# Another norm of x, another order of VectorE's work in the head, and VectorE in Pool's place for the split tiles

### What is the reference?

```python
mod = silu(c) @ W_ada + b_ada            # 1024 -> 6 * 1024
shift1, scale1, gate1, shift2, scale2, gate2 = split(mod, 6)
h = rms_norm(x, g_pre_mix) * (1.0 + scale1) + shift1      # x: 512 x 1024
q_lat, kv_lat, k_rope, z, xbc, dt, gate_a, gate_b = split(h @ W_in)
A  = mla_attention(q_lat, kv_lat, k_rope, ...) @ W_oA     # 8 heads, causal
Bo = mamba2_mixer(z, xbc, dt, ...) @ W_oB     # conv of 4 taps, chunked scan, 8 groups
mix = (sigmoid(gate_a) * A + sigmoid(gate_b) * Bo) @ W_out
x = x + gate1 * rms_norm(mix, g_post_mix)
h2 = rms_norm(x, g_pre_mlp) * (1.0 + scale2) + shift2
x = x + gate2 * rms_norm(square(relu(h2 @ W1)) @ W2, g_post_mlp)
```

### Which lines change?

The squares of x, each in a buffer of its own, are multiplied by a full matrix of ones, which leaves their sum in every row; ScalarE takes the root and VectorE the reciprocal, in place of the one-column products, Pool's power and a replication by PE. Tiles of x are multiplied by x_inv one tile ahead, and ScalarE applies gain and shift. The first W_ada sums (tiles 0 and 8) stand in front of the norm. Pool masks the seam before the rounding, in one tile in place of two. The kv results leave PSUM by ScalarE and VectorE in turn, their squares are taken afterwards. The work on dt, k_rope and the latents is cut into steps (kd, dts, kr, lat) at later places, the attention steps move back by one to three blocks, the later W_ada sums become steps behind the convolutions from block 7 on, and each of them is made at its step. All rests of split tiles are made by VectorE. The transfers of the constants and the row of parameters change places in the queue.

```diff
-    order = [("crep",), ("rmsx",), ("rep_x",)]
+    order = [("crep",), ("rmsx",)]
...
-    ahead = {0: [("pre",) + BLOCKS[HEAD]], 1: [("pre",) + BLOCKS[HEAD + 1]]}
-    links = {2: [("mm", "ql", 0, 0, 2), ("ev", "ql", 0), ("kd",)],
-             3: [("fold", "ql", 0), ("dt_own",)], 4: [("qrms",), ("dt_sum",)], 5: [("qrep",), ("lat_t",)],
-             6: [("uq",), ("seg",)], 7: [("uq_t",)], 8: [("uk",), ("qr_t",), ("kr_t",)], 9: [("sc",)]}
-    links |= {11 + kb: [("turn_p", kb)] for kb in range(TB)} | {15: [("pv",)], 16: [("uv",)]}
-    c_steps = {3: ("cc", 0), 9: ("cc", 1)}
+    ql = [("mm", "ql", 0, 0, 2), ("ev", "ql", 0)]
+    before = {0: [("pre",) + BLOCKS[HEAD], ("kd",)], 1: [("pre",) + BLOCKS[HEAD + 1]], 2: [("cc", 0), ("dts",)],
+              3: [("cc_t", 0), ("fold", "ql", 0)], 4: [("dt_sum",), ("seg",)], 5: [("kr",), ("lat",)], 6: [("lat_t",)],
+              7: [("uq",)], 8: [("uq_t",)], 9: [("uk",), ("qr_t",)], 10: [("kr_t",)], 11: [("sc",)], 12: [("cc", 1)], 13: [("cc_t", 1)]}
+    before |= {14 + kb: [("turn_p", kb)] for kb in range(TB)} | {18: [("pv",)], 19: [("uv",)]}
+    behind = {1: [("kvs",)], 2: ql + [("dt_own",)], 4: [("qrms",), ("cc_s", 0)], 5: [("qrep",)], 14: [("cc_s", 1)]}
     first_fill = 3
...
-        for _ in range(2 if adas and at >= HEAD else 0):
-            order += [adas.pop(0)] if adas else []
-        order += ahead.get(at, [])
         if at >= HEAD + 2:
             order.append(("pre", kind, f))
-        order += links.get(at, [])
+        order += before.get(at, [])
         later.append([])
         order += later.pop(0)
         order.append(("conv", kind, f))
-        later[T_LATE].append(("turn", kind, f))
-        if at in c_steps:
-            order.append(c_steps[at])
-            later[0].append(("cc_t", c_steps[at][1]))
-            later[1].append(("cc_s", c_steps[at][1]))
+        late = T_LATE + (at <= HEAD)
+        later[late - 1].append(("turn", kind, f))
+        if at >= FIRST_ADA:
+            order += [adas.pop(0) for _ in range(min(2, len(adas)))]
         if kind == "X" and f % 2 == 1:
-            for m, step in ((T_LATE + 1, "state"), (T_LATE + 2, "y"), (T_LATE + 4, "y_t")):
+            for m, step in ((late, "state"), (late + 1, "y"), (T_LATE + 3, "y_t")):
                 later[m].append((step, f // 2))
             for p, (_, last) in enumerate(Y_PARTS):
                 if f // 2 == last - 1:
-                    for m, step in ((T_LATE + 4, "y_gate"), (T_LATE + 5, "yrms"), (T_LATE + 6, "yrep")):
+                    for m, step in ((late + 3, "y_gate"), (late + 4, "yrms"), (late + 5, "yrep")):
                         later[m].append((step, p))
+        order += behind.get(at, [])
...
-LO_BY = ["dve" if _s < HEAD_SPLITS or STREAM[_u][0] == "C" else "pool" for _s, _u in enumerate(SPLITS)]
+LO_BY = ["dve"] * len(SPLITS)
...
-    while _to >= 0 and any(STREAM[_u][3] and UNIT_STEP[_u] + LAND_STEPS > _i and not of_later_ada(_u)
+    while _to >= 0 and any(STREAM[_u][3] and UNIT_STEP[_u] + LAND_STEPS > _i
                            for _u in range(max(0, SPLITS[_to] - RAW + 1))):
...
+            if u == RAW - 2:
                 sp.dma_start(row[:, :], a["row"]).then_inc(S["row_in"], 16)
+                sp.dma_start(con[:, :], a["con"]).then_inc(S["con_in"], 16)
...
-                    for tb in range(TB):
-                        ins = pe.matmul(out[:, tb:tb + 1], sqx[:, c % 2, tb * P:(tb + 1) * P], ones[:, 0:1],
-                                        start=c == 0 and tb == 0, stop=c == KC - 1, skip_group_check=True)
-                    ins.then_inc(S["sqx_used"] if c < KC - 1 else S["a_done"], 1)
-            elif kind == "rep_x":
-                out = free_a(pe, step)
-                pe.wait_ge(S["rstd_x"], 1)
-                pe.wait_ge(S["con_in"], 16)
-                for tb in range(TB):
-                    ins = pe.matmul(out[:, tb * P:(tb + 1) * P], lat_rstd[:, tb:tb + 1].broadcast_to([P, P]), ident,
-                                    start=True, stop=True)
+                    ins = pe.matmul(out[:, :], ones[:, :], x_sq[c], start=c == 0, stop=c == KC - 1)
...
-                pe.wait_ge(S["h_edge"], c + 1)
+                pe.wait_ge(S["h_hi"], c + 1)
                 at_k = slice(c % KV_ROWS * KVD, (c % KV_ROWS + 1) * KVD)
-                for tb in range(TB):
-                    for n, (hx, wx) in enumerate(((hhi, whi), (hhi, wlo), (hlo, whi))):
-                        ins = pe.matmul(outs[tb][:, 0:KVD], hx[:, c, tb * P:(tb + 1) * P], wx[:, kv % RING, at_k],
-                                        start=c == 0 and n == 0, stop=c == KC - 1 and n == 2)
+                for tb in (2, 3, 0, 1):
+                    for n, wx in enumerate((whi, wlo)):
+                        pe.matmul(outs[tb][:, 0:KVD], hhi[:, c, tb * P:(tb + 1) * P], wx[:, kv % RING, at_k],
+                                  start=c == 0 and n == 0, stop=False)
+                pe.wait_ge(S["h_lo"], c + 1)
+                for tb in (2, 3, 0, 1):
+                    ins = pe.matmul(outs[tb][:, 0:KVD], hlo[:, c, tb * P:(tb + 1) * P], whi[:, kv % RING, at_k],
+                                    start=False, stop=c == KC - 1)
...
-            wait(act, S["sqx_used"], c - 1)
-            act.activation(sqx[:, c % 2, :], xt[:, c, :], ACT.Square).then_inc(S["sq_x"], 1)
-        for q in range(4):
-            act.wait_ge(x_in[q], 16)
-        act.activation(x_own[:, :, :], xt[:, :, PREV:WIN], ACT.Copy).then_inc(S["x_kept"], 1)
+            act.activation(x_sq[c], xt[:, c, :], ACT.Square).then_inc(S["sq_x"], 1)
+        act.wait_ge(S["half_set"], 4)
+        act.activation(root_of[:, :], eps_col[:, :], ACT.Sqrt)
+        ps, free = a_ready(act, ("rmsx",))
+        act.activation(x_inv, ps[:, :], ACT.Sqrt, scale=1.0 / D, bias=eps_col[:, 0:1]).then_inc(free, 1)
...
+                act.wait_ge(S["x_n"], c + 1)
+                act.wait_ge(S["g_set"], c + 1)
+                act.activation(xt[:, c, :], xt[:, c, :], ACT.Identity, scale=g_mix[:, c:c + 1], bias=mod[:, c:c + 1])\
+                   .then_inc(S["h_f"], 1)
                 if c % KV_ROWS == 0:
                     hi_of(act, c)
                     hi_of(act, c + 1)
-                act.wait_ge(S["h_t"], c + 1)
-                act.wait_ge(S["ada_v"], ADA_ORDER.index(KC + c) + 1)
-                act.activation(hhi[:, c, :], xt[:, c, :], ACT.Identity, bias=mod[:, c:c + 1]).then_inc(S["h_hi"], 1)
-                act.activation(h_own[:, c, :], xt[:, c, PREV:WIN], ACT.Identity, bias=mod[:, c:c + 1])\
-                   .then_inc(S["h_own"], 1)
+                act.wait_ge(S["h_edge"], c + 1)
+                act.activation(hhi[:, c, :], xt[:, c, :], ACT.Copy).then_inc(S["h_hi"], 1)
+                act.activation(h_own[:, c, :], xt[:, c, PREV:WIN], ACT.Copy).then_inc(S["h_own"], 1)
...
+                act.wait_ge(S["kv_done"], 1)
+                act.activation(kvd[:, 2, :], W[0][:, 0:KVD], ACT.Copy).then_inc(w_free[0], 1)
+                ps, free = a_ready(act, step, 0)
+                act.activation(kvd[:, 0, :], ps[:, 0:KVD], ACT.Copy).then_inc(free, 1)
+            elif kind == "kvs":
+                for n in range(2):
+                    act.wait_ge(w_free[n], 1)
+                    taken(act, ("kv",), n)
                 for tb in range(TB):
-                    if tb < 2:
-                        ps, free = a_ready(act, step, tb)
-                    else:
-                        act.wait_ge(S["kv_done"], tb - 1)
-                        ps, free = W[tb - 2], w_free[tb - 2]
-                    act.activation(lat_sq[:, tb, :], ps[:, 0:RANK], ACT.Square, accum_out=lat_sum[:, tb:tb + 1])\
+                    act.activation(lat_sq[:, tb, :], kvd[:, tb, 0:RANK], ACT.Square, accum_out=lat_sum[:, tb:tb + 1])\
                        .then_inc(S["lat_sq"], 1)
-                    act.activation(kvd[:, tb, :], ps[:, 0:KVD], ACT.Copy).then_inc(free, 1)
             elif kind == "kd":
...
-                while later_ada and UNIT_AT["ada", later_ada[0], 0] < SPLITS[split[0]]:
-                    modulate(later_ada.pop(0))
...
+        def gain(c):
+            dve.wait_ge(S["ada_v"], ADA_ORDER.index(KC + c) + 1)
+            dve.scalar_tensor_tensor(g_mix[:, c:c + 1], mod[:, KC + c:KC + c + 1], 1.0, vcol("g_pre_mix", c),
+                                     ALU.add, ALU.mult).then_inc(S["g_set"], 1)
+
+        def x_normed(c):
+            dve.tensor_tensor(xt[:, c, :], xt[:, c, :], x_inv, ALU.mult).then_inc(S["x_n"], 1)
...
+            if kind == "crep":
+                taken(dve, step, 1)
+                dve.wait_ge(S["vec_in"], 16)
+                modulate(0)
+                modulate(KC)
+                gain(0)
+                continue
             if kind == "rmsx":
-                mean(step, D, lat_ms[:, :], P, TB)
-                continue
-            if kind in ("crep", "rep_x"):
+                taken(dve, step)
+                step_v(dve.reciprocal(x_inv, x_inv))
```

(139 more changed lines are left out.)

49 lines of the change are left out of this document (21 added, 28 removed).

### What does the profiler show before the change?

The page is one execution under the profiler, slowest core; times in us unless marked ns, Lnnn a source line. Parts: engine busy times, 40 slices in busy tenths (PEclk is TensorE's granted clock), DMA queues, the critical chain, the costliest instruction groups (busy, mean ns, idle before and its releaser), DMA issues.

```text
span 513.2 us, 5473 instructions; the slowest of 8 cores (500.7 to 513.2 us)
## 1 busy us (share of the span) xinstructions
PE 425.0 (83%) x1981; PEld 263.3 (51%) x1981; DVE 225.0 (44%) x471; ACT 138.0 (27%) x224; POOL 90.1 (18%) x68
## 2 busy tenths in 40 slices
PE   7859969491799999929999999999998579866763
PEld 5758857370646855717674776866532233211112
DVE  1499946696417457994534545336211210000002
ACT  3252353623235334431223243222100101100000
POOL 0112420142203001961101255001000000000000
PEclk9999998786679999978999999999999869999996
DMA  8999970729136890870690896433799999999990
GB/s 233 329 343 334 331 246 0 233 89 319 57 123 219 253 306 2 252 280 1 241 291 4 280 309 227 165 123 124 242 282 337 347 333 309 346 345 315 337 325 23
DMA packets 33148, 118.76 MB, mean 231 GB/s; under 512 B 3809, under 2 KB 4065, under 8 KB 33122
## 3 DMA queue, kind: packets, MB, share of 16 engines
q1 hardware_dynamic: 32832, 118.25, 69.1%
q10 hardware_dynamic: 290, 0.16, 0.2%
HBM read 118.14 MB, written 0.26 MB: 231 GB/s over the span
## 4 chain that ended last, share of the span: by engine, by line
PE 51%; issue 21%; DVE 12%; DMA 10%; ACT 3%; POOL 1%; SPq 0%; POOLq 0%; DVEq 0%; ACTq 0%
PE bank L733 18%; DMA raw<-in_w 10%; PE bank L811 9%; DVE raw L1161 5%; PE bank L770 3%; PE bank L682 3%; PE bank L744 3%; PE bank L763 2%; DVE wlo L546 2%; PE bank L912 1%; PE bank L927 1%; DVE xt L1215 1%; DVE h_parts L1223 1%; DVE cv L1239 1%; PE bank L784 1%
## 5 line engine op out<-in xcount | busy, mean ns | idle before, releaser
L733 PE MATMUL bank<-h_parts,whi 128*128 128x512 f32 x320 | 105.7, 413 | 3.5 <-ACT kvd L1051 3.5
L546 POOL TENSOR_TENSOR wlo<-raw,whi 128x1024 fp32r<-128x1024 f32 x20 | 60.2, 3016 | 134.0 <-ACT whi L541 133.8
L1161 DVE CUSTOM_DVE_ANT_0 raw<-raw,silu_c,vec 128x1024 f32<-128x1024 f32 x48 | 67.9, 1447 | 18.1 <-DMA raw<-in_w 18.1
L733 PEld LDWEIGHTS bank<-h_parts,whi 128*128 128x128 f32 x320 | 61.7, 198 | 26.0 <-issue 12.8
L733 PE MATMUL bank<-h_parts,wlo 128*128 128x512 f32 x160 | 64.5, 403 | 0.0
L1239 DVE SCALAR_TENSOR_TENSOR cv<-bank,vec,cv 128x255 f32<-128x255 f32 (+1 forms) x144 | 58.2, 471 | 14.2 <-ACT cv L1013 14.1
L811 PE MATMUL bank<-raw,xt 128*64 128x512 f32 x160 | 41.8, 614 | 17.1 <-DMA raw<-in_w 15.2
L541 ACT ACTIVATE whi<-raw 128x1024 fp32r<-128x1024 f32 (+1 forms) x36 | 36.3, 1024 | 58.2 <-DMA raw<-in_w 51.1
L1426 DVE COPY tmp<-bank 128x512 f32<-128x512 f32 x2 | 1.4, 692 | 97.0 <-PE bank L820 97.0
L1468 POOL TENSOR_TENSOR rstd<-ms,minus_half 64x1 f32<-64x1 f32 (+2 forms) x7 | 6.0, 855 | 167.8 <-DVE ms L1193 167.8
L811 PE MATMUL bank<-raw,tmp 128*64 128x512 f32 x128 | 31.7, 631 | 4.4 <-DMA raw<-in_w 2.6
(11 more groups left out here) (211 smaller groups left out, 527.7 us busy)
## 6 DMA issues: line engine op xcount, KB each, us to landing
raw<-in_w SPq DMA_DIRECT2D x217, 512.0 KB, 10.8
xt<-in_xt SPq DMA_DIRECT2D x4, 512.0 KB, 8.6
raw<-in_w SPq DMA_DIRECT2D x4, 352.0 KB, 14.4
con<-in_con SPq DMA_DIRECT2D x1, 492.5 KB, 11.5
out<-tmp SPq DMA_DIRECT2D x1, 256.0 KB, 2.1
row<-in_row SPq DMA_DIRECT2D x1, 160.0 KB, 16.8
vec<-in_vec ACTq DMA_DIRECT2D x1, 153.0 KB, 7.9
seg_e<-in_c ACTq DMA_DIRECT2D x1, 4.0 KB
```

What stands on the lines that cost most here:

```text
L546: eng.tensor_tensor(wlo[:, s % RING, 0:n], raw[:, SPLITS[s] % RAW, 0:n], whi[:, s % RING, 0:n].bitcast(F32), ALU.subtract).then_inc(S["w_l ...
L733: ins = pe.matmul(W[n % 2][:, :], wx[:, s % RING, cols], hx[:, k, :], start=k == 0 and m == 0, stop=k == KC - 1 and m == 2)
L1161: dve.tensor_tensor_reduce(w, w, silu_c[:, :], 1.0, vcol("b_ada", m), ALU.mult, ALU.add, mod[:, m:m + 1]).then_inc(S["ada_v"], 1)
```

### How fast was the old version?

| | |
|---|---|
| median of three runs | 517.19 us (515.32 to 519.27) |
| profiled execution | 515.01 us |
| its span on the slowest core | 513.2 us (cores: 500.7 to 513.2) |
| PE busy | 425.0 us, 83% |
| VectorE (DVE) busy | 225.0 us, 44% |
| ScalarE (ACT) busy | 138.0 us, 27% |
| Pool busy | 90.1 us, 18% |
| DMA | 118.76 MB, mean 231 GB/s |
| chain that ended last | PE 51%, issue 21%, DVE 12%, DMA 10% |

### What was expected?

It took VectorE to bound the head, late-freed ring slots to cause DMA waits in the middle, and weight transfer to bound the rest. Head minus 10 and middle minus 3 made 517 minus 13, 504 us, range 490 to 516.

### What happened to the run time?

Change in run time: +5.4%.

The changed kernel took 548.53 us (median of four runs, 541.56 to 553.16) against 517.39 us for the kernel before on the same chip: the ratio is 1.054, 95% interval 1.045 to 1.063. It is slower by 5%. (In some executions the cores of one die run at a lower granted clock than the others, and the ratios leave such executions out, which is why 548.53 over 517.39 gives more than 1.054.)

A forecast was written before the change was run, and what follows sets the result against it.

The forecast's parts named there:

- The head: Kernel start up to the wide convolution products at 75.89 us, before which only norm, W_ada sums and first split tiles run: minus 10 us.
- the 8.7 that I took: In the head: eight 128x512 matmuls against ones at 1.089 us replace sixty-four one-column matmuls of 13.78 us, 5 us less.
- not 7 to 8: In the head: the first normed tile was to come 7 to 8 us earlier, a shift carried to the head's end.
- where I had put 2: In the head: leaner kvd evictions and the dt work moved behind them were to give 2 us more.
- the limit of the head: VectorE was said to limit the head, busy 14.79 us of 15, with the DMA full too but running ahead.
- Middle: minus 3: From 76 us on: faster splits and W_ada sums with own steps shorten some DMA waits from late-freed ring slots, minus 3 us.
- The rests on VectorE: From 76 us on: twenty splits go from 3.016 us on Pool to 1.26 on VectorE, 25 us more there, 60 less on Pool.
- The rival that I named: Middle: 25 us land in VectorE's full stretches, in-order weight waits hold up taps, plus 15 us, 522 us; slower by over 1%: 0.11.
- The part for the own tokens: The rest after the middle: bound by weight transfer that starts only when the ring frees, it just shifts.

### Why was the prediction wrong?

I forecast 504 us, faster; the kernel took 548.5 us, 5% slower. The main cause, stated outright: a weight tile is split by ScalarE, which rounds it, and VectorE, which makes the rest, and in both kernels the splits stand at least four steps of the program behind the release of their ring slot (sums made on demand not counted), 15 of the 28 behind the head exactly four in the kernel before and 17 in the changed one. In the new order, above all with the W_ada sums from block 7 on and behind the convolution, the weights have not landed by then, and both engines wait in program order with the convolution taps and the W_ada sums behind them, whose slots the next transfers need. With the distance raised from 4 to 16 steps and nothing else changed, the changed kernel took 507.7 us, 0.981 of the kernel before on the same chip; ScalarE's wait for weights fell from 84.1 us to none.

- The head was to give 10 us and gave 9.7: the convolution products start at 66.17 us in place of 75.89. The way there was partly other than I said. The products of the squares with the matrix of ones took 9.83 us in the chain, 1.1 more than the 8.7 that I took; I had priced eight at 1.089 us, and the trace has sixteen rows, six of about 1.06 us and ten of about 0.59, so that the nearness is in part luck. And I gave the reciprocal no price of its own: it took 3.37 us for 128x512. So the first normed tile came 4.3 us earlier, not 7 to 8. The other 5.4 us, where I had put 2, came behind it: from that tile to the convolution products it took 44.1 us in place of 49.5. Which of the edits gave them was not tested. I called VectorE the limit of the head for its 14.79 us of 15 from 45 to 60 us, but PE was busy 14.63 us there and the DMA share was 1.01; in the changed kernel PE stands at 15.00, VectorE at 14.38 and the DMA share at 0.99, so the row does not single VectorE out.
- "Faster splits and W_ada sums with steps of their own should shorten some [DMA waits]. Middle: minus 3." This is the step that failed. From the end of the head to ob the middle took 39.0 us more. Sums with steps of their own are not harmful in themselves: pinned at their old places (from block 4 on, ahead of the block's products) in the kernel before they made it about 3% faster, by cores at like clocks. But from block 7 on and behind the convolution they made that same kernel 3.7% slower (ratio 1.037), with ScalarE's wait for weights at 99.6 us in place of 41.3; and with the sums back at the old places the changed kernel was 1.5% slower than before in place of 5.4%. I read the sums as work on VectorE and did not ask what their place does to the ring.
- The rests on VectorE were priced by their busy time, 25 us, and that was right to some us: 42.0 us for all 36, 22 more than before. The price was elsewhere: an instruction that waits blocks the rest of its engine's program. In VectorE's program the taps and the W_ada sums stand behind a rest, and in the changed kernel it stood idle 85.0 us ahead of its rests. With Pool's rests put back the changed kernel was at 1.032 in place of 1.054.
- The rival that I named, in-order waits for weights that hold up the taps, was the true mechanism, but I gave it 15 us and a chance of one in ten, and tied it to VectorE's full stretches. The middle grew by 39.0 us, and VectorE was busy 15.66 us of 30 from 200 to 230 us, where it had been busy 28.88: no full stretch was needed, and ScalarE's half of the split, which I did not look at, waits just as VectorE's does.
- The part for the own tokens shifts with what is ahead of it, as I said: 135.5 us became 138.5.

A lower clock went with the waits. From 200 to 345 us TensorE's mean granted clock on the profiled core was 0.82 in place of 0.96, a larger share of the lower of its two levels (1.2 and 2.4 GHz): from 200 to 230 us the trace has it busy throughout, at 0.81, and from 260 to 290 us it worked 16.32 us of 30, at 0.77. It was busy 441.6 us over the kernel in place of 425.0 although its list has 56 matmuls less. With the splits later, and nothing else changed, it was busy 423.7 us at a mean of 0.93 from 200 to 345 us. But 0.82 is not all the work of the waits: in the same execution four cores (0, 1, 6 and 7) had 0.88 to 0.91 in that stretch. They still took 530.2 to 539.6 us, where the cores of the kernel before took 500.7 to 513.2, so that most of the loss stands without the lowest clock. How much of it the clock makes is open.

That the engines wait in program order is what the chain shows (rounding at 248.04, 265.49 and 278.30 us, each just behind a landing, the taps behind each), and the Trainium skill, page "PSUM — Partial Sum Buffer", section "Engine vs sequencer instructions", says the same: the queues of ScalarE, VectorE and GpSimd are strict FIFO. The trace agrees: from 257.0 to 266.6 us VectorE did nothing ahead of a rest, and every tap and sum behind it started later; from 80 to 385 us such idle time is 80.9 us, and 7.9 us once the weights are in time.

What stays open: how the loss divides between the place of the sums, VectorE's rests and the other steps that were moved, which no run moved alone (with the sums put back the changed kernel was at 1.015, with Pool's rests put back at 1.032, in place of 1.054), and what VectorE's rests cost once no weight is late. That the later place of the sums makes splits meet late weights is shown; why is read from the chain alone, the slots being freed in one bunch behind the taps.

### What carries over to other kernels?

A step that waits for a transfer must be placed by when the data lands, not by when the slot was freed: count the microseconds between the two in the trace (here 4.7 to 7.9 us of waiting were left behind four steps; a number of steps that is enough in one order need not be so in another) and look whether its engine also frees the next slots. Before moving an operation to a faster engine, list what stands behind it in that engine's program, as its waits move along with its busy time. And a sum or copy that frees a ring slot is part of the transfer schedule: when it moves, the landings move, and every place that was derived from the old order has to be looked at again.

### What did the runs show of the hardware?

- The reciprocal of a 128x512 f32 tile took 3354 ns on VectorE, where a product of two such tiles took 685 ns. The Trainium skill, page "VectorE: DVE Perf Modes", section "Walkthrough: the 8-slice pipeline in each mode", says that reciprocal runs as an iterative divide with a repeat count of 8; the trace has it at 4.9 times the product.
- An f32 product of 128x128 with 128x512 stands in the trace as two matmuls, 16 rows for 8 products: the six that started from 8.1 to 12.5 us had a median of 1061 ns and the ten from 13.4 us on one of 592 ns, though the granted clock is given as 1.00 for the whole window from 0 to 15 us. Why is not shown.
- The sum of an engine's waits for weights does not price them: the ratio was 1.032 with 97.4 us of them on ScalarE (the changed kernel with Pool's rests put back) and 1.054 with 84.1 (the changed kernel), where VectorE waited 85.0 us as well; and taking all of ScalarE's 51.1 us out of the kernel before changed nothing that could be measured (0.997).
